# A hybrid attention and experts layer: one attention head's subtraction and another's logits moved to earlier places in the order of steps

### What is the reference?

```python
def sliding_window_gqa(q, k, v, sinks, band_bias):
    ...
    logits = jnp.einsum('bcqkgd,bcskd->bckgqs', qc, kb).astype(jnp.float32) * (HEAD_DIM ** -0.5) + band_bias
    ...
    probs = jax.nn.softmax(jnp.concatenate([logits, sink], axis=-1), axis=-1)[..., :-1]
    out = jnp.einsum('bckgqs,bcskd->bcqkgd', probs.astype(v.dtype), vb)

def stick_breaking(q, k, v):
    for blk in range(s // SB_BLOCK):
        ...
        z = jnp.einsum('bqhd,bkhd->bhqk', q[:, start:end], k[:, :end]).astype(jnp.float32) * (HEAD_DIM ** -0.5)
        ...
        log_1mb = jnp.where(strict, jax.nn.log_sigmoid(-z), 0.0)
        log_w = jax.nn.log_sigmoid(z) + lax.cumsum(log_1mb, axis=3, reverse=True) - log_1mb
        wts = jnp.where(strict, jnp.exp(log_w), 0.0)
        outs.append(jnp.einsum('bhqk,bkhd->bqhd', wts.astype(v.dtype), v[:, :end]))

def hybrid_mixer(h, ...):
    ...
    y_lru = rg_lru(lru_x, lru_gate, ...)      # multiplied by gelu(lru_gate)
    y = jnp.concatenate([group_rms(y_lru, g_lru), group_rms(y_swa, g_swa), group_rms(y_sb, g_sb)], axis=-1)
    return y @ w_out + b_out
```

### What does the change do?

Three things in the order of the steps. The second half of the window's softmax on VectorE (the wait for the exponentials, the reciprocal, the product of the weights) becomes a step of its own, `weights`, behind `s` of head 2. The logits of head 3 (`z`, 3) and the values of head 2 (`a`, 2) now come ahead of the jobs `g2` and `g3`, where the logits came behind `g2` and the values right behind those; `g1` stays ahead of both. No operation is added, removed or resized.

```diff
@@ -174,8 +174,8 @@
-         + [("a", 1)] + jobs("g0", "w0", "w1", "w2", "w3") + [("window", 0), ("s", 2)] + jobs("g1", "g2") + [("z", 3)]
-         + [("a", 2)] + jobs("g3", "t0", "t1", "t2", "t3") + [("lru", 2), ("squares", 0), ("s", 3)]
+         + [("a", 1)] + jobs("g0", "w0", "w1", "w2", "w3") + [("window", 0), ("s", 2), ("weights", 0)] + jobs("g1")
+         + [("z", 3), ("a", 2)] + jobs("g2", "g3", "t0", "t1", "t2", "t3") + [("lru", 2), ("squares", 0), ("s", 3)]
@@ -852,6 +852,7 @@
                         last.then_inc(win_max, 1)
+                    elif what == "weights":
                         dve.wait_ge(win_exp, 1)
                         dve.tensor_tensor(psums[:, :], psums[:, :], esink[:, :], ALU.add)
                         dve.drain()
```

### What did one profiled run look like?

How to read it: one execution, slowest core, us unless ns; L and a number is a source line. 1 busy time by engine, 2 the same in 40 slices (tenths; PEclk the granted TensorE clock), 3 DMA queues, 4 the chain that set the end, 5 groups by cost and what they waited for, 6 DMA issues and landing times.

```text
span 1446.8 us, 20294 instructions
## 1 busy us (share of the span) xinstructions
PE 1415.7 (98%) x6451; PEld 1088.1 (75%) x6451; DVE 1215.9 (84%) x1000; ACT 969.7 (67%) x701; POOL 503.8 (35%) x319
## 2 busy tenths in 40 slices
PE   6999989999999999999999999999999999999996
PEld 3466554778888888888888888888888888888874
DVE  5633377599999999999999999999999999999985
ACT  2245750277777777777777777777777777777771
POOL 4401124143333344444334433343333333333002
PEclk9999999999999999999999999999999999999998
DMA  7211136489999999999999999999999999999944
GB/s 264 78 62 58 41 128 243 190 333 368 375 378 383 380 380 389 385 378 373 386 383 381 379 380 387 385 386 383 380 376 378 379 376 383 381 374 377 358 165 132
DMA packets 86029, 459.32 MB, mean 317 GB/s; under 512 B 11884, under 2 KB 26482, under 8 KB 36850
## 3 DMA queue, kind: packets, MB, share of 16 engines
q1 hardware_dynamic: 75486, 431.92, 75.9%
q0 software_dynamic: 9072, 24.39, 7.2%
q10 hardware_dynamic: 1444, 2.66, 0.7%
HBM read 443.92 MB, written 23.66 MB: 323 GB/s over the span
## 4 chain that ended last, share of the span: by engine, by line
PE 78%; DVE 1%; DVEq 0%; issue 0%; ACT 0%; ACTq 0%
PE banks L1824 72%; PE banks L1793 2%; PE banks L1799 2%; PE banks L1860 1%; DVE raw L1752 0%; PE banks L1787 0%; DVE stats L1767 0%; DVE glu_lin L1623 0%; DVEq L1768 0%; DVE raw L1745 0%; DVEq L1627 0%; PE banks L1806 0%; ACT hi L1402 0%; PE banks L1929 0%; DVE glu_lin L1629 0%
## 5 line engine op out<-in xcount | busy, mean ns | idle before, releaser
L1588 DVE TENSOR_TENSOR lo<-raw,hi 128x2048 fp32r<-128x2048 f32 x383 | 863.3, 2288 | 68.5 <-ACT hi L1402 66.7
L1402 ACT ACTIVATE hi<-raw 128x2048 fp32r<-128x2048 f32 x382 | 729.9, 1920 | 242.9 <-PE banks L1824 242.9
L1824 PE MATMUL banks<-hi,x_hi 128*128 128x512 f32 x1040 | 285.2, 395 | 2.8 <-DVE glu_lin L1623 1.5
L1824 PE MATMUL banks<-lo,x_hi 128*128 128x512 f32 x1040 | 278.9, 389 | 0.0
L1824 PE MATMUL banks<-hi,x_lo 128*128 128x512 f32 x1040 | 278.8, 389 | 0.0
L1505 POOL TENSOR_SCALAR sel<-cst,rank_e 128x128 bf16<-128x128 f32 x120 | 208.7, 1751 | 138.1 <-issue 138.1
L1824 PEld LDWEIGHTS banks<-lo,x_hi 128*128 128x128 f32 x1040 | 195.2, 188 | 41.3
L1824 PEld LDWEIGHTS banks<-hi,x_lo 128*128 128x128 f32 x1040 | 195.2, 188 | 41.1
L1824 PEld LDWEIGHTS banks<-hi,x_hi 128*128 128x128 f32 x1040 | 190.4, 188 | 39.8 <-issue 3.5
L1525 POOL DMA_INDIRECT acc_dram<-ye,dst_row x31 | 50.0, 1612 | 363.8 <-ACT ye L1423 363.8
L1824 PE MATMUL banks<-hi,a_hi 128*128 128x512 f32 x496 | 156.2, 396 | 0.0
(11 more groups left out here) (282 smaller groups left out, 1199.9 us busy)
## 6 DMA issues: line engine op xcount, KB each, us to landing
raw<-in_w_exp_in SPq DMA_DIRECT2D x256, 1024.0 KB, 7.6
raw<-in_w_exp_out SPq DMA_DIRECT2D x128, 1024.0 KB, 7.1
raw<-in_w_in SPq DMA_DIRECT2D x9, 1024.0 KB, 8.0
raw<-in_w_out SPq DMA_DIRECT2D x4, 1024.0 KB, 5.0
x<-in_x SPq DMA_DIRECT2D x4, 512.0 KB, 6.0
h_dram<-x SPq DMA_DIRECT2D x4, 512.0 KB, 2.9
bias_in<-bias_dram SPq DMA_DIRECT2D x128, 3.0 KB
raw<-acc_dram SPq DMA_DIRECT2D x4, 512.0 KB, 5.1
```

The lines of the kernel that those rows point to most:

```text
L1402: act.activation(hi[:, c0 % PARTS, :], raw[:, ring_slot(c0), :], ACT.Copy).then_inc(hi_done, 1)
L1588: dve.tensor_tensor(lo[:, c0 % PARTS, :], raw[:, ring_slot(c0), :], w_hi.bitcast(F32), ALU.subtract).then_inc(lo_done, 1)
L1824: last = pe.matmul(psum[:, bank + n, :], s[:, k, :], w[:, at:at + 512], start=(first and m == 0 and new), stop=(closes and m == steps - 1 ...
```

### How long did it take before?

| | before |
|---|---|
| median of 3 runs | 1448.64 us (1448.42 to 1449.2) |
| profiled execution | 1448.55 us |
| its span in the profile | 1446.8 us |
| TensorE matmul busy | 1415.7 us, 98% |
| VectorE busy | 1215.9 us, 84% |
| ScalarE busy | 969.7 us, 67% |
| GpSimd busy | 503.8 us, 35% |
| TensorE busy from 155 to 195 us | 38.24 of 40 us |
| TensorE busy from 195 to 225 us | 27.41 of 30 us |
| granted TensorE clock in both stretches | 1.00 |

### What did the forecast say?

Where the change acts, TensorE's order of work was taken to set the time: a new wait of some 3.3 us less the old 1.76 gives about +1.6 us, moving all behind it, hence 1450.3 us, range 1448.2 to 1452.2.

### Faster or slower?

Change in run time: +0.19%.

| | before | changed |
|---|---|---|
| median | 1448.41 us (1447.91 to 1449.2, 14 runs) | 1451.03 us (1450.23 to 1452.85, 14 runs) |
| ratio, 95% interval | | 1.0019 [1.0011, 1.0026] |
| span of the profiled execution | 1446.8 us | 1449.2 us |
| mean granted clock, profiled execution | 0.996 | 0.995 |

The changed kernel is 2.6 us slower by the medians. Two lines of its page show no more than that; the shares are those of before.

What follows compares the result with a forecast made beforehand.

Steps and rivals of the forecast that it cites:

- within 0.2%: Whole kernel: the case that its time stays within 0.2% of the kernel before, chance 0.82; slower had 0.13.
- The old wait goes: TensorE ahead of the last suffix sums: the 1.76 us wait vanishes, the last head's logs coming some 5 us earlier.
- A new wait of 3.3 us opens ahead of the third head's values: TensorE idles some 3.3 us there, as VectorE's weights product delays GpSimd's selects to about 171.3 us.
- Sum: 3.3 - 1.76, about 1.6 us: At the last suffix sums: new wait less the old one makes the kernel about 1.6 us slower.
- All behind it moves along: Root mean squares, output projection, router and experts, behind the last suffix sums, move with the about +1.6 us.
- The other side: selects undisturbed, some 1447.0 us: Selects at full speed beside the product, and earlier logs shorten ScalarE's chain to the norms and TensorE's later waits: 1447.0 us.

### Why was the prediction right, and the term it left out?

The kernel became 2.6 us slower (1451.03 against 1448.41 us, ratio 1.0019 [1.0011, 1.0026]); 1.6 us slower was forecast, 1450.3 us in a range of 1448.2 to 1452.2, "within 0.2%" the likeliest of the three cases, and that case held by a hair, with an interval that reaches beyond it. The main cause is the one that was named: the third head's exponential now ends while VectorE multiplies the window's weights, and GpSimd's four selects, which stand between that exponential and TensorE's next product, are blocked until the product ends. They took 2.56 us instead of 1.03, and TensorE, which had only one gate product left to cover them, waited 3.12 us where it had waited 1.76.

- *The old wait goes.* It was said that TensorE's 1.76 us wait ahead of the last suffix sums would vanish. It did: that row has no idle time in the changed kernel. The last head's masked logs were ready at 183.7 us instead of 187.6, some 4 us earlier (5 were forecast), of which 0.57 us had come about ahead of this stretch. The wait was put down to the chain from the third head's exponential alone, and that was not all of it: in the kernel before VectorE's two rows for these logs took 2.74 and 1.57 us beside work of GpSimd's, where for each of the three heads before they took 1.49 and 0.90, together 1.92 us less. The last section has the rows; no run tested it.
- *A new wait of 3.3 us opens ahead of the third head's values, since the selects are held up by the product.* Measured: a gap of 3.12 us, selects of 2.56 us instead of 1.03, ending 0.89 us behind the product. The Trainium skill, on the page "SBUF — State Buffer", section "SBUF: two separate sides", states it as a rule: a VectorE instruction with two inputs in SBUF and a GpSimd instruction that reads SBUF exclude each other for the whole instruction, and the one that starts first keeps its way. The trace agrees: 1.03 us for the selects with the product held back, 2.56 beside it, of which the first alone took 1.82, to 0.15 us behind the product's end. That this, and not the order by itself, makes the loss is shown: with the product alone held until the selects are done, the gap was 1.59 us and the time 1447.95 us. The overlap by itself does not make it either: with TensorE's old order the selects took 2.56 us as well, no gap opened, and the time was 1447.67 us.
- *Sum: 3.3 - 1.76, about 1.6 us.* The wait's part was 3.12 - 1.76 = 1.36 us in the trace. The step that was mis-sized is the price of a gap: it was taken as its length, with the work behind it at full pace. In the profiled execution the granted clock stood at 0.50 (1.2 GHz) from about 171.4 to 174.8 us, behind the gap that ended at 170.62, and the rows there took 1.84 us more; with products that nobody reads in the gap the same rows ran at full pace. The page "TensorE: Matmul & The Clock Gate" of the Trainium skill (section "Part 1: The HAM clock gate") names two states of this gate, 1.2 GHz by default or after idleness and 2.4 GHz under work; the 0.50 and 1.00 of the trace agree.
- *Average worth of the clock.* It is less than that one execution shows. Filling only this gap with products that nobody reads lowered the time from 1451.03 to 1450.88 us, no measurable gain. With this gap and another filled in the changed kernel, and two in the kernel before, the two kernels lay 1.6 us apart instead of 2.6. So of the 2.6 us some 1.3 (by the profiles' rows) to 1.6 (by the medians) are wait, and the rest is probably clock. That last share is argued, not shown: the runs spread over 0.8 to 4.2 us, the intervals of the ratios over more than 2, and where in each execution the clock falls, one profile per kernel cannot tell.
- *All behind it moves along.* It did: 2.38 us later at the last suffix sums, 2.26 at the experts' first product (294.61 against 292.35 us), 2.4 at the end of the span.
- *The other side: selects undisturbed, some 1447.0 us.* The first half was made true by holding the product back, and gave 1447.95 us, level with the kernel before (ratio 0.9996 [0.9987, 1.0005]): a gap of 1.59 us takes the place of the 1.76 us wait, no more. The second half, shorter waits of TensorE's behind the last suffix sums, did not come: the wait ahead of the second sum of squares was 2.28 us there, 2.29 in the kernel before and in the changed one. The part of the change that is worth something is the earlier subtraction: with TensorE's old order it took away the wait and opened no gap, 1447.67 us, 3.4 us under the whole change, though not safely under the kernel before (ratio 0.9994 [0.9985, 1.0003]).

### What carries over to other kernels?

Moving a step earlier on one engine moves all that it releases, and the question is what those will now run beside: here four selects, 1.03 us together, landed on a VectorE product of 2.29 us with two inputs and took 2.56. When work that covered a wait (a gate product of 7 us) is moved behind it, lay the released chain against what cover is left, operation by operation. Price a new gap of TensorE above its length, since the clock may fall behind it, and compare kernels by medians, as the falls differ from execution to execution.

### What did the runs show of the hardware that was not expected?

VectorE's work was drawn out beside GpSimd's as well. VectorE's rows for the last head's logs (L801, and L805, the masks) and GpSimd's rows beside them (L710, L712: the experts' biases split into parts), in the kernel before:

```profile
182.50 2.12 POOL L710 TENSOR_TENSOR qbd<-qbd,bias_parts 32x1024 f32<-32x1024 f32 x1
183.23 2.74 DVE L801 SCALAR_TENSOR_TENSOR raw<-raw 128x1280 f32<-128x1280 f32 x1 [11.52 <-ACT raw L588]
184.75 2.12 POOL L712 CAST bias_parts<-qbd 32x1024 bf16<-32x1024 f32 x1
186.04 1.57 DVE L805 TENSOR_TENSOR raw<-raw,cst 128x128 f32<-128x128 f32 x4
```

With the earlier subtraction and TensorE's old order, where GpSimd was done with this work at 182.50 us:

```profile
182.34 1.51 DVE L801 SCALAR_TENSOR_TENSOR raw<-raw 128x1280 f32<-128x1280 f32 x1 [12.46 <-ACT raw L588]
183.92 0.94 DVE L805 TENSOR_TENSOR raw<-raw,cst 128x128 f32<-128x128 f32 x4
```

The logs started only 0.9 us earlier there (0.4 of it since the whole stretch did) and were ready 2.75 us earlier, since the two rows took 1.86 us less. By these rows the old wait of 1.76 us hung on what GpSimd did beside the logs too; moving that work alone was not tested. In the changed kernel the masks took 3.50 us beside the same work, which cost nothing, as TensorE came for them only at 190.05.

The clock's falls move about. In the profiles it fell behind a gap of 3.12 us (changed kernel), behind one of 2.28 us (earlier subtraction alone), and in five of the seven profiles once more between about 274 and 284 us, among small products with gaps of 0.22 us. In its profile the kernel before did not lose it behind its gaps of 1.76 and 2.29 us, nor did the changed kernel behind its own of 2.29. The mean granted clock of single executions ran from 0.995 to 0.998 for the kernel before and from 0.995 to 0.997 for the changed one.

The opening of the run differs too. The same 16 first products, a row of each profile (kernel before, changed kernel, its gap filled), took 7.09 to 8.19 us:

```profile
18.32 7.44 PE L1070 MATMUL banks<-hT,raw 128*128 128x512 f32 x16
```

```profile
18.10 7.09 PE L1071 MATMUL banks<-hT,raw 128*128 128x512 f32 x16
```

```profile
18.54 8.19 PE L1071 MATMUL banks<-hT,raw 128*128 128x512 f32 x16
```

The granted-clock column reads 1.00 there, though eight transposes at 9.61 us take 1.94 us and eight of the same size at 235.24 us 1.04, in the kernel before. That a late opening goes with fewer falls later would explain why filling one gap gained so little; it was not tested.
